# Expert outputs added by accumulating scatters to residual rows in memory, in place of stored pairs

### What is the reference?

```python
def hier_moe(x, w_group, b_group, w_expert, b_expert, w1, w3, w2):
    ...
    top_v, top_i = lax.top_k(e_sel, TOP_K)
    top_w = jax.nn.softmax(top_v, axis=-1) * g_w
    w_e = jnp.sum(jax.nn.one_hot(top_i, EXPERTS_PER_GROUP, dtype=jnp.float32) * top_w[..., None], axis=1)
    combine = w_e[:, None, :] * g_onehot[:, :, None]
    ...
    for gi in range(N_GROUPS):
        hg = jax.nn.silu(jnp.einsum('td,edf->tef', xt, w1[gi])) * jnp.einsum('td,edf->tef', xt, w3[gi])
        hg = hg.astype(jnp.float32) * combine[:, gi, :, None]
        y = y + jnp.einsum('tef,efd->td', hg, w2[gi].astype(jnp.float32))

def reference(...):
    ...
        hn = rms_norm(x, norm2_g[i])
        x = x + hier_moe(hn, moe_w_group[i], ...)
    return rms_norm(x, final_norm_g)
```

### What does the change do?

The routing weights (shares) travel in the slot table's second column, and the outputs are multiplied with them at eviction. x1 is stored to `sum_rows`, whose last 128 rows take the pads; each expert's scatter adds to `sum_rows` for all 128 slots and waits for the scatter before it. Pads have row numbers from T on, which the gather skips (`xg` is zeroed once). At the end `xres` is loaded from `sum_rows`, with no additions. The unrolling of ScalarE's and VectorE's loops goes from 4 to 8 steps.

```diff
+        sum_rows = nc.dram_tensor("sum_rows", [T + P, D], f32, kind="Internal").ap()
-        pair_rows = nc.dram_tensor("pair_rows", [2 * T, D], f32, kind="Internal").ap()
...
             for t in range(NT):
+                sp.wait_ge(x1_ready, t + 1)
+                sp.dma_start(sum_rows[t * P:(t + 1) * P, :], xres[:, t, :]).then_inc(x1_out, 16)
+                if t == 0:
+                    sp.dma_start(sum_rows[T:T + P, :], xres[:, t, :]).then_inc(x1_out, 16)
                 sp.wait_ge(h2_ready, t + 1)
                 sp.dma_start(hn2_rows[t * P:(t + 1) * P, :], h2[:, t, :]).then_inc(h2_out, 16)
...
             for t in range(NT):
-                for c in range(2):
-                    sp.dma_start(pair[c][:, t, :], pairs[t, :, c, :]).then_inc(yg_in[t], 16)
+                sp.dma_start(xres[:, t, :], sum_rows[t * P:(t + 1) * P, :]).then_inc(sum_in[t], 16)
...
+            nc.gpsimd.memset(xg[:, :, :], 0.0).then_inc(xg_zero, 1)
...
+            pool.wait_ge(shares_ready, 2)
             pool.wait_ge(slots_ready, 1)
...
+            pool.wait_ge(x1_out, 16 * (NT + 1))
...
                 pool.indirect_dma_start(xg[:, h, :], None, hn2_rows,
-                                        bass.IndirectOffsetOnAxis(ap=idx[:, b, 0:1], axis=0)).then_inc(xg_in[h], 16)
+                                        bass.IndirectOffsetOnAxis(ap=idx[:, b, 0:1], axis=0),
+                                        bounds_check=T - 1, oob_is_err=False).then_inc(xg_in[h], 16)
 
             def scatter(i, h, b):
 
                 pool.wait_ge(yb_a, i + 1)
                 pool.wait_ge(yb_v, i + 1)
+                pool.wait_ge(rows_out[1 - h], (i + h) * 8)
                 pool.sem_inc(pool_pass, 1)
-                pool.indirect_dma_start(pair_rows, bass.IndirectOffsetOnAxis(ap=idx[:, b, 1:2], axis=0), yb[:, h, :], None,
-                                        bounds_check=2 * T - 1, oob_is_err=False).then_inc(rows_out[h], 16)
+                pool.indirect_dma_start(sum_rows, bass.IndirectOffsetOnAxis(ap=idx[:, b, 0:1], axis=0), yb[:, h, :], None,
+                                        compute_op=ADD).then_inc(rows_out[h], 16)
...
-                fn(yb[:, h, 0:512], banks["big"][2 * h][:, :], ACT.Copy).then_inc(yb_a, 1)
+                fn(yb[:, h, 0:512], banks["big"][2 * h][:, :], ACT.Copy, scale=shares[:, b, 1:2]).then_inc(yb_a, 1)
...
-                nc.vector.tensor_copy(yb[:, h, 512:1024], banks["big"][2 * h + 1][:, :]).then_inc(yb_v, 1)
+                ts(yb[:, h, 512:1024], banks["big"][2 * h + 1][:, :], shares[:, b, 1:2], None, MUL).then_inc(yb_v, 1)
...
             for t in range(NT):
-                dve.wait_ge(yg_in[t], 32)
-                for c in range(2):
-                    ins = stt(xres[:, t, :], pair[c][:, t, :], rs[11 + c][:, t:t + 1], xres[:, t, :], MUL, ADD)
...
+                final_scale(t)
```

More of the change, by code:

```diff
@@ L35 @@
 SCALE = HD ** -0.5
-K_ID, K_DIST, K_TRI, K_ONE, K_E128, K_REV, K_DLT, K_END = 0, 128, 512, 640, 768, 784, 800, 816
+K_ID, K_DIST, K_TRI, K_ONE, K_E128, K_REV, K_DLT, K_IOTA, K_END = 0, 128, 512, 640, 768, 784, 800, 816, 944
 R_G1, R_CW, R_CB, R_BR, R_BI, R_LAM, R_BG, R_END = 0, 8, 24, 28, 36, 44, 52, 60
@@ L55, in constants @@
     c[:, K_DLT:K_DLT + C] = (p[:, None] % C) == np.arange(C)[None, :]
+    c[:, K_IOTA:K_IOTA + P] = np.arange(P)
     token = p[:, None, None] + P * np.arange(NT)[None, None, :] + 0 * np.arange(2)[None, :, None]
-    ids = np.stack([token, 2 * token + np.arange(2)[None, :, None]], axis=-1).astype(np.int32)
+    ids = np.stack([token, 0 * token], axis=-1).astype(np.int32)
     return c, ids
@@ L267, in hybrid_block @@
         idx = sb("idx", [P, IW, 2], i32)
+        shares = idx[:, :, :].bitcast(f32)
         ntot = sb("ntot", [1, 1], i32)
@@ L328, in hybrid_block @@
         bge = X[:, 2208:2228]
-        blank = X[:, 2240:2240 + 2 * (NSLOT // P + 2)].bitcast(i32).rearrange("p (n c) -> p n c", c=2)
+        blank = X[0:NSLOT // P + 2, 2240:2240 + 2 * P].bitcast(i32).rearrange("p (n c) -> p n c", c=2)
         h2T = late[:, 0:2048].rearrange("p (b k s) -> p b k s", b=2, k=KT)
-        pair = (h2, mix[:, :].rearrange("p (t d) -> p t d", t=NT))
         xg = xrp[:, 0:2048].rearrange("p (b d) -> p b d", b=2)
@@ L381, in hybrid_block @@
         gate_used = sem("gate_used")
-        yg_in = [sem(f"yg_in{t}") for t in range(NT)]
+        x1_ready, x1_out, sum_in = sem("x1_ready"), sem("x1_out"), [sem(f"sum_in{t}") for t in range(NT)]
         wn_ready, scan_mul, scan_add = sem("wn_ready"), sem("scan_mul"), sem("scan_add")
@@ L388, in hybrid_block @@
         zero_ready, slot_zero, w_arg, w_exp = sem("zero_ready"), sem("slot_zero"), sem("w_arg"), sem("w_exp")
+        shares_ready = sem("shares_ready")
         mask_ready, n_ready, slots_ready, slot_out = sem("mask_ready"), sem("n_ready"), sem("slots_ready"), sem("slot_out")
@@ L391, in hybrid_block @@
         w13_hi, w13_lo, w13_used, idx_in, xg_in = sem("w13_hi"), sem("w13_lo"), sem("w13_used"), [sem("idx_in0"), sem("idx_in1")], [sem("xg_in0"), sem("xg_in1")]
+        xg_zero = sem("xg_zero")
         xg_turned, rows_hi, rows_lo, hid_full, silu_done, hh_ready = sem("xg_turned"), sem("rows_hi"), sem("rows_lo"), sem("hid_full"), sem("silu_done"), sem("hh_ready")
@@ L394, in hybrid_block @@
         rows_out = [sem("rows_out0"), sem("rows_out1")]
-        acc_ready, out_sq, out_root, out_ready, out_in = sem("acc_ready"), sem("out_sq"), sem("out_root"), sem("out_ready"), sem("out_in")
+        out_sq, out_root, out_ready, out_in = sem("out_sq"), sem("out_root"), sem("out_ready"), sem("out_in")
         w_in_v = w_in.rearrange("(k p) c -> p k c", p=P)
@@ L596, in _ @@
             sp.wait_ge(n_ready, 1)
-            pairs = pair_rows.rearrange("(t p c) d -> t p c d", p=P, c=2)
             for t in range(NT):
-                for c in range(2):
-                    sp.dma_start(pair[c][:, t, :], pairs[t, :, c, :]).then_inc(yg_in[t], 16)
+                sp.dma_start(xres[:, t, :], sum_rows[t * P:(t + 1) * P, :]).then_inc(sum_in[t], 16)
             for t in range(NT):
@@ L722, in _ @@
             pool.dma_start(bge[:, NGRP:NGRP + E], b_expert.partition_broadcast(P)).then_inc(late_in, 16)
-            nc.gpsimd.memset(blank[:, :, 0:1], 0).then_inc(zero_ready, 1)
-            nc.gpsimd.memset(blank[:, :, 1:2], 2 * T).then_inc(zero_ready, 1)
+            nc.gpsimd.tensor_scalar(blank[:, :, 0:1], cst[0:NSLOT // P + 2, K_IOTA:K_IOTA + P].unsqueeze(2), float(T), None,
+                                    ADD).then_inc(zero_ready, 1)
+            nc.gpsimd.memset(blank[:, :, 1:2], 0).then_inc(zero_ready, 1)
             pool.wait_ge(zero_ready, 2)
@@ L760, in scatter @@
                 pool.wait_ge(yb_v, i + 1)
+                pool.wait_ge(rows_out[1 - h], (i + h) * 8)
                 pool.sem_inc(pool_pass, 1)
-                pool.indirect_dma_start(pair_rows, bass.IndirectOffsetOnAxis(ap=idx[:, b, 1:2], axis=0), yb[:, h, :], None,
-                                        bounds_check=2 * T - 1, oob_is_err=False).then_inc(rows_out[h], 16)
+                pool.indirect_dma_start(sum_rows, bass.IndirectOffsetOnAxis(ap=idx[:, b, 0:1], axis=0), yb[:, h, :], None,
+                                        compute_op=ADD).then_inc(rows_out[h], 16)
+            pool.wait_ge(xg_zero, 1)
             for i in range(2):
@@ L1379, in silu, with rows_done @@
                 fn(sg[:, h, :], banks["sc"][0][:, 0:FE], ACT.Silu).then_inc(silu_done, 1)
-            def rows_done(i, h):
+            def rows_done(i, h, b):
                 act_e.wait_ge(y_full, i + 1)
                 act_e.wait_ge(rows_out[h], (i - h) * 8)
-                fn(yb[:, h, 0:512], banks["big"][2 * h][:, :], ACT.Copy).then_inc(yb_a, 1)
+                fn(yb[:, h, 0:512], banks["big"][2 * h][:, :], ACT.Copy, scale=shares[:, b, 1:2]).then_inc(yb_a, 1)
             def h2_turned(t):
@@ L1415, in _, with step @@
             act_e.wait_ge(full["sc"], SC.index("rank") + 1)
-            def step(i, slot, second, first=False, last=False):
-                h = slot % 2
+            def step(i, b, second, first=False, last=False):
+                slot, h = b % 4, b % 2
                 for c in range(0 if last else KC - 1):
@@ L1425, in step @@
                 if not first:
-                    rows_done(i - 1, 1 - h)
+                    rows_done(i - 1, 1 - h, (b - 1) % IW)
             rows_in(0, 0, True)
@@ L1430, in _ @@
             step(1, 1, True)
[L1431 to L1436, removed]
+            for i in range(2, IW - 1):
+                step(i, i, False)
+            with act_e.Fori(IW - 1, rest + 3, IW) as g:
+                for j in range(IW):
+                    step(g + j, (j - 1) % IW, False)
+            step(rest + 3, IW - 1, False, last=True)
+            rows_done(rest + 3, 1, IW - 1)
             for t in range(NT):
-                act_e.wait_ge(acc_ready, t + 1)
+                act_e.wait_ge(sum_in[t], 16)
```

(19 more changed lines are left out.)

### What did one profiled run look like?

The page is one execution under the profiler, slowest core; times in us unless marked ns, Lnnn a source line. Parts: engine busy times, 40 slices in busy tenths (PEclk is TensorE's granted clock), DMA queues, the critical chain, the costliest instruction groups (busy, mean ns, idle before and its releaser), DMA issues.

```text
span 839.8 us, 9885 instructions
## 1 busy us (share of the span) xinstructions
PE 712.2 (85%) x3396; PEld 479.3 (57%) x3396; DVE 400.1 (48%) x662; ACT 326.0 (39%) x475; POOL 360.1 (43%) x458
## 2 busy tenths in 40 slices
PE   2979899968999999699899999999506999999950
PEld 1866667656666656466677644345505777666620
DVE  3797745373555444452522014121413677766717
ACT  6426666723555521113314300010303556555503
POOL 3382846674777778968900200000451233332110
PEclk9898999979999999899999999999656999999985
DMA  7321122220022033142234752820543799999436
GB/s 226 89 84 51 51 75 52 76 76 26 26 75 76 4 85 89 34 104 63 61 83 108 213 195 76 279 96 25 192 143 112 243 377 361 346 350 361 141 140 263
DMA packets 113935, 116.04 MB, mean 138 GB/s; under 512 B 14700, under 2 KB 100872, under 8 KB 113832
## 3 DMA queue, kind: packets, MB, share of 16 engines
q1 hardware_dynamic: 104384, 99.10, 37.4%
q0 software_dynamic: 6400, 14.88, 5.2%
q10 hardware_dynamic: 3112, 1.54, 0.8%
HBM read 104.94 MB, written 12.66 MB: 140 GB/s over the span
## 4 chain that ended last, share of the span: by engine, by line
PE 54%; POOL 15%; issue 10%; DVE 6%; SPq 5%; ACT 5%; DMA 4%; POOLq 1%; ACTq 1%; DVEq 0%
PE big L816 8%; PE big L1057 7%; PE big L826 6%; PE big L828 5%; PE big L827 5%; PE big L1125 5%; PE tp L796 4%; POOL X L686 3%; POOL X L682 3%; SPq L553 3%; PE sc L1102 3%; PE sc L1104 2%; PE sc L1103 2%; PE big L1001 2%; SPq L557 2%
## 5 line engine op out<-in xcount | busy, mean ns | idle before, releaser
L826 PE MATMUL big<-hnh,wh 128*128 128x512 f32 x336 | 140.0, 417 | 4.7 <-DVE wl L462 4.7
L827 PE MATMUL big<-hnl,wh 128*128 128x512 f32 x336 | 134.3, 400 | 0.0
L828 PE MATMUL big<-hnh,wl 128*128 128x512 f32 x336 | 134.0, 399 | 0.0
L462 DVE TENSOR_TENSOR wl<-wraw,wh 128x1024 fp32r<-128x1024 f32 x36 | 55.8, 1556 | 60.0 <-ACT wh L1202 58.8
L826 PEld LDWEIGHTS big<-hnh,wh 128*128 128x128 f32 x336 | 65.2, 194 | 27.7 <-issue 8.5
L827 PEld LDWEIGHTS big<-hnl,wh 128*128 128x128 f32 x336 | 65.6, 195 | 13.8 <-issue 1.0
L828 PEld LDWEIGHTS big<-hnh,wl 128*128 128x128 f32 x336 | 65.1, 194 | 14.5
L1125 PE MATMUL big<-r,late 128*128 128x512 f32 x128 | 58.1, 596 | 4.6 <-DMA r<-in_moe_w 3.0
L733 POOL TENSOR_TENSOR w13l<-r,w13h 128x1024 fp32r<-128x1024 f32 x4 | 9.4, 2378 | 120.1 <-ACT w13h L1373 120.1
L816 PE MATMUL big<-act,wplain 128*128 128x512 f32 x128 | 57.6, 593 | 0.0
L1102 PE MATMUL sc<-w13h,xgTh 128*128 128x512 f32 x128 | 53.5, 418 | 4.6 <-DVE xgTl L1851 4.6
(11 more groups left out here) (286 smaller groups left out, 1368.6 us busy)
## 6 DMA issues: line engine op xcount, KB each, us to landing
r<-in_moe_w SPq DMA_DIRECT2D x32, 1024.0 KB, 11.9
wraw<-in_w_in SPq DMA_DIRECT2D x38, 512.0 KB, 4.0
h<-in_moe_w SPq DMA_DIRECT2D x8, 1024.0 KB, 12.2
act<-in_moe_w SPq DMA_DIRECT2D x8, 1024.0 KB, 12.8
wlate<-in_w_out SPq DMA_DIRECT2D x8, 512.0 KB, 4.3
r<-in_x SPq DMA_DIRECT2D x4, 512.0 KB, 6.2
wraw<-in_w_in SPq DMA_DIRECT2D x8, 256.0 KB, 3.6
wplain<-in_w_branch SPq DMA_DIRECT2D x4, 512.0 KB, 4.4
```

Of the source, the lines that this page charges most:

```text
L462: tensor_tensor(wl[:, m % 2, :], wraw[:, m % WR, :], wh[:, m % 2, :].bitcast(f32), SUB).then_inc(lo_done(m)[0], 1)
L826: mmul(bank[:, :], w[0][:, k, :], hnh[:, k, :], start=(k == 0), stop=False)
L827: mmul(bank[:, :], w[0][:, k, :], hnl[:, k, :], start=False, stop=False)
L828: ins = mmul(bank[:, :], w[1][:, k, :], hnh[:, k, :], start=False, stop=(k == KT - 1))
```

### How long did it take before?

| | us |
|---|---|
| median of 3 runs | 838.42 (838.14 to 838.46) |
| profiled execution | 841.52, its span 839.8 |
| PE busy in the span | 712.2 (85%) |
| DVE / ACT / POOL busy | 400.1 / 326.0 / 360.1 |
| DMA, hardware queue q1 | 99.10 MB, 37.4% of 16 engines' span |
| DMA, software queue q0 | 14.88 MB, 5.2% |

### Did it help?

New time over old: 1.014, so slower.

The changed kernel takes 848.18 us (median of 4 runs, 847.92 to 850.18) where the kernel before takes 838.44 in the same comparison: a ratio of 1.014, with a 95% interval of 1.0112 to 1.0169. It is slower by 9.7 us.

A forecast was written before the change was run, and what follows sets the result against it. TensorE and the DMA engines were both taken as full in the expert loop, so more DMA work lengthens it. 838.4 + 18 + 0.5 - 11 + 2 = 848, forecast 846 us as some reads may hide; range 826 to 862 us.

The forecast's parts named there:

- the read of each target that the engine pays for: Expert loop: each adding scatter reads its target rows before adding, 0.5 MB more an expert if the engine pays.
- Loop: Loop over 16 experts: extra DMA work costs 1.4 us an expert at 350 GB/s, some 18 us over 13 experts.
- Pads: Expert loop: scatter writes all 128 rows, 0.25 MB more for pad rows; the pads' gather goes, about 0.25 MB less.
- The wait between scatters: Expert loop: a scatter takes 7.3 us to land and waits for the one before; over 10 us the chain sets pace.
- Last scatter: Tail behind the loop: the last scatter takes longer, 2 us added.
- Loads, norm and store: Tail: 2 MB come in place of 4 and no addition is left, 11 us less.
- root and scale: Tail: root and scale after the data has come, 3 us.
- The store: End of the tail, after root and scale: 3 us.
- The routing: Routing: 0.5 us added.
- The rival: Loop: an accumulating row costs no more than a plain one, 10 us an expert stays; 829 us; chance of faster 0.42.
- the tail's saving: Tail: half the bytes loaded and no additions, 11 us less, before 2 us back for a longer last scatter.

### Why was the prediction right, and which of its sizes were off?

The prediction was 846 us, from a sum of 848, slower than before (838.4); 848.2 was measured.

**The main cause: an added row takes a DMA engine twice as long as a stored one, in a loop where the DMA engines were already full.** The traces show rows of 4 KB at about 327 ns when added (1904 of the 2048 added rows between 320 and 340 ns) and about 160 ns when stored or gathered. With the additions alone taken out, and the same 128 rows stored, the kernel took 828.6 us, ratio 0.990 in place of 1.014: the loop over the experts went from 162.5 to 147.1 us and the tail behind it from 24.7 to 20.2. The weights' own queue took 314 us of all engines in that kernel and 312 with the additions, so it is not that the weights' packets became slower. The prediction had named this, as the read of each target that the engine pays for. The Trainium skill, "DMA: Bandwidth & Descriptors", section "SDMA does more than copy", says that each DMA engine has small compute units inline with the data stream, and lists an addition that reduces two streams; 327 ns beside 160 fit two streams in place of one.

**Loop, forecast +18 us, measured +13.5.** The price of an expert was about right: 1.4 us of all engines was forecast, and the time of the software queue, which carries the gathered and scattered rows, rose by 24.2 us over 16 experts, 1.5 each. What failed is the step that charged it in full to 13 experts. Weights loaded ahead stood between the stream and TensorE: from 660 to 700 us PE stayed busy for 40.00 us while the rate had already fallen from 350 to 314 GB/s, and its first wait for weights ends at 719.9 us. In all it waited 12.4 us for weights, 9.4 more than before. The rest of the 13.5 is largely TensorE's clock, which no term had. These are its rows in the changed kernel (start, us, what it did, and in brackets the idle time before); in the second table, of the same stretch, the granted clock is the third number from the end:

```profile
743.92 3.67 PE L1137 MATMUL big<-r,late 128*128 128x512 f32 x8 [1.96 <-DMA r<-in_moe_w]
...
757.43 6.44 PE L1137 MATMUL big<-r,late 128*128 128x512 f32 x8 [3.28 <-DMA r<-in_moe_w]
...
770.29 3.60 PE L1137 MATMUL big<-r,late 128*128 128x512 f32 x8
```

```profile
745.00:757.00 12.00, 9.15 (x41) 6.42 (x39) 7.42 (x9) 6.18 (x8) 4.05 (x3) 0.97 1.05 294
757.00:764.00 7.00, 6.57 (x11) 2.95 (x12) 0.19 (x2) 0.09 (x1) 0.00 (x0) 0.57 1.05 363
764.00:770.00 6.00, 6.00 (x31) 4.98 (x31) 4.10 (x5) 4.18 (x6) 2.24 (x2) 1.00 1.10 354
```

After a wait of 3.28 us the granted clock was 0.57, mostly the 1.2 GHz level in place of 2.4, and eight matmuls took 6.44 us in place of 3.67, 2.8 us more. After the wait of 3.53 us ahead of 794 us it happened again: 5.18 in place of 3.60, 1.6 us more. Together 9.4 + 2.8 + 1.6 = 13.8, beside 13.5.

**Pads, forecast as 0.25 MB more written and 0.25 MB less gathered.** In the mean over the engines that is right: with all rows stored and none added, the queue took 42.2 us, beside 43.7 before. What this step leaves out is where the rows lie: bytes over 16 engines price them only if each engine has its share. With the pads left out of the adding scatter, the queue's time fell to 46.2 us but the kernel still took 844.6 us (ratio 1.0098). The real rows of an expert fill the first partitions, and eleven of 16 experts have at most 64 of them; in the scatters of seven experts with 34 to 64 real rows, 6 to 9 added rows ran at once, and the DMA share dipped to 0.5. With the same rows placed two to each four neighbouring partitions, 13 to 16 ran at once and the kernel took 827.9 us (ratio 0.9886). So the change gains over the kernel before once pads are skipped and rows are placed like this. The placing moved the gathered rows as well, and no run tells the two shares apart. The Trainium skill, "DMA: Bandwidth & Descriptors", section "The descriptor swizzle", gives each engine two blocks of four neighbouring partitions of a tile of 128. By that rule the first 64 partitions belong to engines 0 to 7, and for 64 real rows the placing in fours puts 4 on each of the 16; the 13 to 16 rows at once, where the first order had 6 to 9, agree. The same rule explains why placing four rows in each eight neighbouring partitions, 840.7 us, brought little: for 64 rows half of the engines stay without any, and 8 to 10 added rows ran at once. Which engines these are was not seen, since the records don't name the engine of a packet.

**The wait between scatters, forecast as a second pace setter if a scatter took over 10 us.** A scatter took 9.2 us in the median, 11.0 at most, and GpSimd stood 42.4 us in that wait; but with the experts of odd number adding to a second tensor and no wait between scatters, the loop was 162.3 us beside 162.5. It costs 2.0 us ahead of the last scatter and nothing that shows in the loop.

**Last scatter, forecast +2 us, measured +4.9.** This term was mis-sized. The scatter took 6.2 us from its issue to the loads behind it, in place of 3.3, and was issued 2.0 us later because the one before it was still under way. Stored, not added, it took 3.4 us. Skipping its pads didn't shorten it (6.1 us), as the last expert has 122 real rows.

**Loads, norm and store, forecast -11 us, measured -9.8.** Half the bytes come and no additions are left: 24.8 us from the loads' issue to the end became 15.0. Inside, two terms were mis-sized and in part cancel. The forecast gave the data 7 us, and the first block was there after 3.5, with no wait for a later one. It gave root and scale 3 us, and from there to the end of the fourth block's scale it took 8.5 us (836.9 to 845.3), as the blocks follow each other on ScalarE and VectorE. The store took 3.1 us, as forecast. The routing, forecast +0.5, gave +0.1.

The rival, that an added row costs no more than a plain one and the time is 829 us, fails on the 327 ns. Its time is about that of the kernel that stores in place of adding (828.6), where every row does have the plain price. That the total was met so closely is in part luck: the loop was 4.5 us too dear, the last scatter 2.9 too cheap and the tail's saving 1.2 too large, itself out of two larger misses.

What stays open: why adding in the order by fours ends with a loop of 144.5 us, shorter than the 147.1 and 146.1 of the two kernels that store rows in the first order. Most of it is their waits for weights, 2.0 and 1.1 us where the order by fours has none. Imbalance in their gather and store would fit that, but no kernel that stores rows in the order by fours was run, and the ratios (0.9886 beside 0.990 and 0.9883) do not tell the three apart.

### What carries over to other kernels?

Price an accumulating scatter at two plain rows for each row, and read first whether the DMA engines have room where it runs; leaving out pads doesn't help while the rows that stay sit on the same engines. Lay out the live rows of a part-filled tile so that every block of four partitions has its share: here that took the kernel from 844.6 to 827.9 us, and it is an access pattern in the load of the indices. A mean DMA share that falls while an engine waits for data is the sign to look for: from 700 to 740 us it was 0.92 with the real rows on half of the engines, and 1.06 with the rows spread by fours.

### What did the runs show that was not expected?

- Rows of 4 KB take one of two durations, about 160 ns plain and 327 added, with little in between (222 of 3072 packets lie outside the two groups in the changed kernel).
- Half of the added rows gave back only 3.3 us of the 15.4 that the additions cost the loop, and their placing 14.7 us more (159.2 to 144.5).
- In the changed kernel TensorE's waits of 3.3 and 3.5 us were each followed by matmuls at a lower granted clock (0.57 over 7 us after the first), which cost 2.8 and 1.6 us more.
- Each pad that an adding scatter skips still leaves a packet of 8 bytes on the software queue, of about 9 ns; the queue had 6416 packets with and without the pads' rows.
